# A streaming encoder step in float32: squares, routing products and expert loads re-cut

### Which function is being tuned?

```python
def trunk_layer(x, ...):
    xn = rmsnorm(x, norm1_w)
    proj = xn @ w_in                       # 2048 x 15376, then split
    y_r = rglru_branch(...)                # 16 blocks, conv of 4, scan
    hm = mlstm_sequence(...)               # 8 heads of 256
    hm = hm * lax.rsqrt(jnp.mean(hm * hm, axis=-1, keepdims=True) + EPS)   # by head
    y_m = hm * mlstm_norm_w * sigmoid(og)
    mix = sigmoid(mg_r) * (y_r @ w_proj_rnn) + sigmoid(mg_m) * (y_m @ w_proj_mlstm)
    x = x + mix @ w_out
    x = x + hier_moe(rmsnorm(x, norm2_w), ...)
    return x

def hier_moe(x, ...):                      # one group of 4, two experts in it, of 16 experts
    for e in range(16):
        hdn = silu(xf @ w_g[e]) * (xf @ w_u[e])      # 2048 -> 512
        out += gates[:, e:e + 1] * (hdn @ w_d[e])    # 512 -> 2048
```

### What was edited?

- Heads: VectorE adds the two halves of the squares; TensorE multiplies the sum by `ones` once.
- Norm of the rows: the squares of the last chunk of 128 columns are taken from PSUM (bank 5) into a column of their own; TensorE turns that chunk back twice (banks 5 and 4), and no longer waits for VectorE to free bank 7 first.
- Routing: `keep_warm(14)` becomes `keep_warm(4)`; the one-hot products start when the first tile's one-hot rows are there, and run first tile first, instead of waiting for all three and for the count.
- Experts: each 2 MB load becomes two of 1 MB with semaphores of their own; the first half of a slot is loaded again when the first half of its unit is used, and ScalarE waits for each half by itself.

```diff
-        SQ_GROUPS = [(0, 4), (4, 8), (8, 12), (12, 14), (14, 16)]
+        SQ_GROUPS = [(0, 4), (4, 8), (8, 12), (12, 14), (14, 15)]
...
+        def rows_bank(i):
+            return 5 if i == KD - 1 else 7
...
+            def load_half(b, e, k, c):
+                sp.dma_start(half_view(b, k, c), expert_half(e, k, c)).then_inc(slot_rest[b] if c else slot_full[b], 16)
...
             def unit(t, j, e, k):
+                b = (2 + j) % SLOTS_W
+                sp.wait_ge(halves_used, t * 12 + (j - 3))
+                load_half(b, e, k, 0)
                 sp.wait_ge(groups_done, t * 12 + (G_MOE + j - 3))
-                b = (2 + j) % SLOTS_W
-                sp.dma_start(unit_view(b, k), expert_unit(e, k)).then_inc(slot_full[b], 16)
+                load_half(b, e, k, 1)
...
-                pe.wait_ge(sq_h, h + 1)
-                for c in range(2):
-                    last = pe.matmul(bank[5][:, 0:U], ones[:, :], sq[:, c * U:(c + 1) * U], start=(c == 0), stop=(c == 1))
-                last.then_inc(pe_ss, 1)
+                pe.wait_ge(sq_added, h + 1)
+                pe.matmul(bank[5][:, 0:U], ones[:, :], sq[:, 0:U], start=True, stop=True).then_inc(pe_ss, 1)
...
-                if i > 0:
+                if 0 < i < KD - 1:
                     pe.wait_ge(x2_ready, i)
                 for a, (t, n) in enumerate(UT):
-                    last = pe.transpose(bank[7][0:n, a * P:(a + 1) * P], x2t[i % 4][:, t:t + n], ident[:, :])
+                    last = pe.transpose(bank[rows_bank(i)][0:n, a * P:(a + 1) * P], x2t[i % 4][:, t:t + n], ident[:, :])
                 last.then_inc(x2_rows, 1)
+                if i == KD - 1:
+                    for a, (t, n) in enumerate(UT):
+                        last = pe.transpose(bank[4][0:n, a * P:(a + 1) * P], x2t[i % 4][:, t:t + n], ident[:, :])
+                    last.then_inc(x2_rows, 1)
...
-            keep_warm(14)
+            keep_warm(4, 0)
+
+            def first_rows_of(b, i):
+                n = UT[i][1]
+                return pe.matmul(bank[4 + b][:, :], oh[0:n, i, :], xntok[0:n, i, b * 4 * P:(b + 1) * 4 * P],
+                                 start=(i == 0), stop=(i == 2))
 
             pe.wait_ge(xn2_ready, 3)
             pe.wait_ge(oh_ready, 1)
+            for b in range(4):
+                first_rows_of(b, 0)
+            pe.wait_ge(oh_ready, 3)
+            for b in range(4):
+                first_rows_of(b, 1)
+                first_rows_of(b, 2).then_inc(first_rows, 1)
             pe.wait_ge(count_read, 1)
-            for b in range(4):
-                for i, (t, n) in enumerate(UT):
-                    last = pe.matmul(bank[4 + b][:, :], oh[0:n, i, :], xntok[0:n, i, b * 4 * P:(b + 1) * 4 * P],
-                                     start=(i == 0), stop=(i == 2))
-                last.then_inc(first_rows, 1)
...
+            def squares_of_last():
+                act.wait_ge(x2_rows, KD)
+                for i, (t, n) in enumerate(UT):
+                    act.activation(junk2[0:n, 0:P], bank[5][0:n, i * P:(i + 1) * P], ACT.Square,
+                                   accum_out=ssq[0:n, i, 5:6]).then_inc(ss2_done, 1)
+                    act.wait_ge(ss2_done, 3 * len(SQ_GROUPS) + i + 1)
...
-                elif q >= 2:
-                    act.wait_ge(groups_done, p(12, G_MOE + q - 1))
+                else:
+                    act.wait_ge(slot_rest[s % SLOTS_W], p(32, (s // SLOTS_W + 1) * 16))
+                    if q >= 2:
+                        act.wait_ge(groups_done, p(12, G_MOE + q - 1))
...
+            def add_squares(h):
+                v.wait_ge(sq_h, h + 1)
+                v.tensor_tensor(sq[:, 0:U], sq[:, 0:U], sq[:, U:2 * U], ALU.add).then_inc(sq_added, 1)
```

More of the change, by code:

```diff
@@ L190, in build @@
         gidx = sb("gidx", [P, 2], I32)
-        SQ_GROUPS = [(0, 4), (4, 8), (8, 12), (12, 14), (14, 16)]
-        ssq = sb("ssq", [P, 3, 5])
+        SQ_GROUPS = [(0, 4), (4, 8), (8, 12), (12, 14), (14, 15)]
+        ssq = sb("ssq", [P, 3, 6])
         RTW = sb("RTW", [P, 6])
@@ L207, in build @@
         slot_full = [sem(f"slot_full{b}") for b in range(6)]
+        slot_rest = [sem(f"slot_rest{b}") for b in range(6)]
         groups_done, dve_evac, act_evac = sem("groups_done"), sem("dve_evac"), sem("act_evac")
@@ L376, in build @@
         sq_h = sem("sq_h")
+        sq_added = sem("sq_added")
         pe_ss = sem("pe_ss")
@@ L461, in build @@
         std2 = sem("std2")
-        cols_e = sem("cols_e")
         exps_e = sem("exps_e")
@@ L580, in _, with expert_half, half_view @@
                     sp.dma_start(wrt[:, :, NG:NG + NE], A["w_router_expert"][0].rearrange("(k p) n -> p k n", p=P)).then_inc(wrt_loaded, 16)
-            def expert_unit(e, k):
+            def expert_half(e, k, c):
                 if k < 4:
[L585 to L590, removed]
+                    w, h = (w_eg if k < 2 else w_eu), KD // 4
+                    r = (2 * (k % 2) + c) * h
+                    return w[:, e, r:r + h, :].rearrange("p e k n -> p (e k) n")
+                r = (k - 4) * (KE // 2) + c
+                return w_ed[:, e, r:r + 1, :].rearrange("p e k n -> p (e k) n")
+            def half_view(b, k, c):
+                return w_raw[b][:, c * HW:(c + 1) * HW].rearrange("p (k n) -> p k n", k=(KD // 4 if k < 4 else 1))
+            def load_half(b, e, k, c):
+                sp.dma_start(half_view(b, k, c), expert_half(e, k, c)).then_inc(slot_rest[b] if c else slot_full[b], 16)
             assert G_MOE % 4 == 0
@@ L594, in _ @@
                 sp.wait_ge(groups_done, G_MOE - 3 + b)
-                sp.dma_start(unit_view(b, b), expert_unit(slice(0, 1), b)).then_inc(slot_full[b], 16)
+                load_half(b, slice(0, 1), b, 0)
+                load_half(b, slice(0, 1), b, 1)
             sp.wait_ge(x2_t, KD)
-            sp.dma_start(unit_view(4, 0), expert_unit(slice(1, 2), 0)).then_inc(slot_full[4], 16)
+            load_half(4, slice(1, 2), 0, 0)
+            load_half(4, slice(1, 2), 0, 1)
             sp.wait_ge(var2, 1)
             sp.wait_ge(x2_stored, 16 * 3)
-            sp.dma_start(unit_view(5, 1), expert_unit(slice(1, 2), 1)).then_inc(slot_full[5], 16)
+            load_half(5, slice(1, 2), 1, 0)
+            load_half(5, slice(1, 2), 1, 1)
             sp.dma_start(nbf, bcast(A["norm_f_w"])).then_inc(nbf_loaded, 16)
@@ L638, in _ @@
                 wait_apart(sp, rounds_ready, slot_full[b], n * (NPAIR * 2 * 16) + LOADS_MOE[b] * 16)
+                wait_apart(sp, rounds_ready, slot_rest[b], n * (NPAIR * 2 * 16))
             wait_apart(sp, rounds_ready, y_stored, n * (NPAIR * 32))
@@ L902, in route_and_turn, with keep_warm @@
                     last.then_inc(logits, 1)
-                if i > 0:
+                if 0 < i < KD - 1:
                     pe.wait_ge(x2_ready, i)
                 for a, (t, n) in enumerate(UT):
-                    last = pe.transpose(bank[7][0:n, a * P:(a + 1) * P], x2t[i % 4][:, t:t + n], ident[:, :])
+                    last = pe.transpose(bank[rows_bank(i)][0:n, a * P:(a + 1) * P], x2t[i % 4][:, t:t + n], ident[:, :])
                 last.then_inc(x2_rows, 1)
-            def keep_warm(count):
+                if i == KD - 1:
+                    for a, (t, n) in enumerate(UT):
+                        last = pe.transpose(bank[4][0:n, a * P:(a + 1) * P], x2t[i % 4][:, t:t + n], ident[:, :])
+                    last.then_inc(x2_rows, 1)
+            def keep_warm(count, b):
                 for _ in range(count):
-                    pe.matmul(bank[4][:, 0:P], ones[:, :], before[:, :], start=True, stop=True)
+                    pe.matmul(bank[b][:, 0:P], ones[:, :], before[:, :], start=True, stop=True)
             for i in range(KD):
@@ L922, in _ @@
             route_and_turn(KD - 1)
-            keep_warm(12)
+            keep_warm(12, 0)
             pe.wait_ge(var2, 1)
-            keep_warm(20)
+            keep_warm(20, 0)
             pe.wait_ge(chosen, 1)
@@ L934, in _ @@
             for j, (_, m) in enumerate(UT):
-                last = pe.matmul(bank[6][:, 0:NE], ones[0:m, :], picked[0:m, j, :], start=(j == 0), stop=(j == 2))
+                last = pe.matmul(bank[3][:, 0:NE], ones[0:m, :], picked[0:m, j, :], start=(j == 0), stop=(j == 2))
             last.then_inc(count_mm, 1)
-            keep_warm(14)
+            keep_warm(4, 0)
[3 more added lines that the diff above has]
+                                 start=(i == 0), stop=(i == 2))
             pe.wait_ge(xn2_ready, 3)
             pe.wait_ge(oh_ready, 1)
-            pe.wait_ge(count_read, 1)
-            for b in range(4):
-                for i, (t, n) in enumerate(UT):
-                    last = pe.matmul(bank[4 + b][:, :], oh[0:n, i, :], xntok[0:n, i, b * 4 * P:(b + 1) * 4 * P],
-                                     start=(i == 0), stop=(i == 2))
-                last.then_inc(first_rows, 1)
+            for b in range(4):
[4 more added lines that the diff above has]
```

(31 more changed lines are left out.)

### Where does the old version spend its time?

One profiled execution on the slowest core, in us unless ns is written; L12 is line 12 of the kernel. 1 busy time (PEld: TensorE's weight loads), 2 busy tenths in 40 slices (PEclk: granted clock), 3 DMA queues, 4 the chain that ended last, 5 costly groups with the idle time before them and its releaser, 6 DMA issues.

```text
span 1872.6 us, 27903 instructions
## 1 busy us (share of the span) xinstructions
PE 1788.5 (96%) x11547; PEld 1585.2 (85%) x11547; DVE 1198.6 (64%) x1392; ACT 1017.1 (54%) x1027; POOL 193.4 (10%) x201
## 2 busy tenths in 40 slices
PE   6999999999999999999999999999999999889894
PEld 6998998999999999999999999998567666666662
DVE  5764635637655555664344355454799999899994
ACT  5334645653443443454333433433689888888883
POOL 4001011000000000000000000000222132202140
PEclk9999999999999999999999999999999999999997
DMA  8555554555555555556566686557899999999983
GB/s 206 159 159 139 158 152 132 157 135 136 135 138 151 150 141 139 156 139 170 158 167 171 161 218 168 158 135 271 305 420 416 422 414 422 403 411 401 382 356 115
DMA packets 382044, 417.93 MB, mean 223 GB/s; under 512 B 15561, under 2 KB 362533, under 8 KB 366739
## 3 DMA queue, kind: packets, MB, share of 16 engines
q1 hardware_dynamic: 372505, 390.42, 63.5%
q0 software_dynamic: 7472, 17.78, 3.4%
q10 hardware_dynamic: 1968, 8.27, 1.3%
HBM read 406.67 MB, written 17.72 MB: 227 GB/s over the span
## 4 chain that ended last, share of the span: by engine, by line
PE 75%; DVE 9%; DMA 7%; issue 6%; ACT 3%; POOL 1%; SPq 0%; DVEq 0%; POOLq 0%; ACTq 0%
PE bank L672 17%; PE bank L674 17%; PE bank L673 17%; DVE w_low L1893 5%; DMA ring<-in_w_exp_down 4%; PE bank L730 2%; PE bank L851 2%; PE bank L852 2%; PE bank L853 2%; PE bank L1000 2%; PE bank L1002 2%; PE bank L1001 2%; ACT w_high L1314 1%; DMA ring<-in_w_exp_up 1%; DVE xs L1904 1%
## 5 line engine op out<-in xcount | busy, mean ns | idle before, releaser
L1474 DVE TENSOR_TENSOR low<-ring,high 128x2048 fp32r<-128x2048 f32 x172 | 394.2, 2292 | 534.3 <-ACT high L1086 533.9
L672 PE MATMUL bank<-x_high,high 128*128 128x288 f32 (+1 forms) x2160 | 649.9, 301 | 0.0
L674 PE MATMUL bank<-x_high,low 128*128 128x288 f32 (+1 forms) x2160 | 642.6, 298 | 0.0
L1086 ACT ACTIVATE high<-ring 128x2048 fp32r<-128x2048 f32 x172 | 329.4, 1915 | 517.4 <-DMA ring<-in_w_in 315.9
L673 PE MATMUL bank<-x_low,high 128*128 128x288 f32 (+1 forms) x1904 | 564.2, 296 | 0.0
L672 PEld LDWEIGHTS bank<-x_high,high 128*128 128x128 f32 x2160 | 406.3, 188 | 8.8 <-issue 7.7
L674 PEld LDWEIGHTS bank<-x_high,low 128*128 128x128 f32 x2160 | 405.8, 188 | 0.0
L673 PEld LDWEIGHTS bank<-x_low,high 128*128 128x128 f32 x1904 | 357.9, 188 | 0.4
L1893 DVE TENSOR_TENSOR w_low<-ring,w_high 128x2048 fp32r<-128x2048 f32 x128 | 287.3, 2285 | 15.3 <-ACT w_high L1314 14.9
L1314 ACT ACTIVATE w_high<-ring 128x2048 fp32r<-128x2048 f32 x128 | 242.1, 1922 | 35.0 <-DMA ring<-in_w_exp_up 19.8
L973 PE MATMUL bank<-w_high,xs 128*128 128x512 f32 x512 | 208.5, 407 | 21.1 <-DVE w_low L1893 14.4
(11 more groups left out here) (373 smaller groups left out, 2319.5 us busy)
## 6 DMA issues: line engine op xcount, KB each, us to landing
ring<-in_w_in SPq DMA_DIRECT2D x120, 1024.0 KB, 5.7
ring<-in_w_exp_up SPq DMA_DIRECT2D x32, 2048.0 KB, 20.3
ring<-in_w_exp_down SPq DMA_DIRECT2D x30, 2048.0 KB, 18.1
OG<-in_w_exp_gate SPq DMA_DIRECT2D x15, 2048.0 KB, 20.3
XG<-in_w_exp_gate SPq DMA_DIRECT2D x15, 2048.0 KB, 19.7
ring<-in_w_proj_rnn SPq DMA_DIRECT2D x20, 1024.0 KB, 5.9
ring<-in_w_proj_mlstm SPq DMA_DIRECT2D x16, 1024.0 KB, 6.0
ring<-in_w_out SPq DMA_DIRECT2D x16, 1024.0 KB, 5.9
```

What stands on the lines that cost most here:

```text
L672: pe.matmul(dst, hi[:, k, :], rhs_high(k), start=(k == 0), stop=False)
L674: last = pe.matmul(dst, lo[:, k, :], rhs_high(k), start=False, stop=(k == KD - 1))
L1086: act.activation(high[n % 4], raw[n % 4], ACT.Copy).then_inc(t_split, 1)
L1474: v.tensor_tensor(low[n % 4], raw[n % 4], high[n % 4].bitcast(F32), ALU.subtract).then_inc(t_rest, 1)
```

### How long did it take before?

| | |
|---|---|
| Time, median of 3 runs | 1873.56 us (1871.7 to 1875.1) |
| Profiled execution, its own time | 1874.17 us |
| Its span | 1872.6 us, 27903 instructions |
| PE busy | 1788.5 us (96%) |
| DVE busy | 1198.6 us (64%) |
| ACT busy | 1017.1 us (54%) |
| HBM | 227 GB/s over the span |

### Faster or slower?

The edit hardly moved the run time (-0.37%).

| | before | after |
|---|---|---|
| Median, 6 runs each | 1874.17 us (1871.7 to 1875.68) | 1867.39 us (1865.82 to 1868.48) |
| Ratio | | 0.9963, 95% interval 0.9953 to 0.9974 |
| Profiled execution, its own time | 1874.17 us | 1865.85 us |
| Its span | 1872.6 us | 1864.1 us |
| PE busy | 1788.5 us | 1782.6 us |

A forecast was written before the change was run, and what follows sets the result against it. TensorE bounds the kernel up to routing, a chain through all engines in routing, loads and VectorE together in the experts. Terms 4 + 0.5 + 2.2 + 1.9 + 1.5 less 1.6 give 8.5 us, so 1865 us, range 1859 to 1871.

The forecast's parts named there:

- the full gain of the one-hot start with free halves: Fast end of the range, 1859 us: one-hot products gain the full 3.7 us and split expert loads cost nothing.
- no gain in the expert stage: Slow end of the range, 1871 us: the expert stage gives nothing or loses a little.
- Heads: half of four records a head, 4 us: Heads: half of the four records of products on ones goes, about 0.5 us for each of eight heads, 4 us.
- Norm: 0.5 us: Norm before routing: taking the last chunk's squares out of PSUM spares about 0.5 us of the chain.
- One-hot products start sooner, which gains 2.2 us once the part that the low clock takes is paid: Routing: one-hot products start at most 3.7 us sooner, partly at half rate at clock 0.50, so 2.2 us counted.
- First reload 1.9 us sooner: Experts: the first reload's first half goes out about 1.9 us sooner, so a saturated queue ends sooner by that.
- Halves earn 3.4 us and 96 more transfers cost 1.6 us: Experts: gains of 1.9 us (first reload) and 1.5 us (last pair), less 1.6 us for added transfers, estimated 0.01 to 0.03 each.
- The 1.5 us that I had counted for the last pair of experts: Last expert pair: ScalarE idles 2.90 us for 2 MB; first half lands 2.5 us sooner, counted as 1.5 us.
- The strongest rival, halves slowing full loads by 3% and costing 14 us: Experts: saturated loads slow 3% over some 480 us, 14 us against 7 saved, about 1880 us; any slower outcome 0.06.

### Why was the prediction nearly right, and what it got wrong?

The change made the kernel 6.9 us faster, ratio 0.9963 (0.9953 to 0.9974). Forecast were 1865 us and a gain of 8.5 us in the sum. Measured were 1867.39 us, inside the range of 1859 to 1871 us. Two parts of about equal size are the main cause. The first is one float32 product on ones in place of two in each of eight heads, in a stretch where TensorE is never idle: with that alone the kernel took 1870.24 us against 1873.3, 3.2 us less (0.9983, 0.9974 to 0.9992). The second is the expert loads in halves: alone they gained 2.2 us (0.9988, 0.9979 to 0.9997), and on top of the rest 3.4 us, since the change with whole loads gained 3.6 us (0.9981, 0.9972 to 0.999). The new norm and routing code alone measured nothing (1.0001, 0.9992 to 1.001). Measured alone, the three parts add up to 5.2 us of the 6.9 (3.2 plus 2.2 less 0.2); what is missing is within the intervals.

The ends of the range were wider than the terms named for them: the full gain of the one-hot start with free halves adds up to 11.6 us, or 1862 us, and no gain in the expert stage to 6.7 us, or 1867 us.

- **Heads: half of four records a head, 4 us.** Right. The traces show 0.53 us a head between the first and the last head, 4.2 us for eight, and the times 3.2 us. VectorE's addition in the first head ended about 1.9 us before TensorE used it, and TensorE was idle ahead of none of these products.
- **Norm: 0.5 us.** Too small in the trace. From the last products of the routing logits to the ranking it was 11.2 us with the old norm, in four traces, and 10.1 to 10.2 us with the new one, in four traces. One reason is that TensorE no longer waits for VectorE to free its bank (0.78 us idle in the kernel before). The times don't show that this 1.1 us arrives: norm and routing alone measured 1.0001 (0.9992 to 1.001). Whether it is lost in the expert stage (513.9 us there against 513.3) or in the spread of runs stays open.
- **One-hot products start sooner, which gains 2.2 us once the part that the low clock takes is paid.** This is the step that failed. I took the stretch of low clock in the one trace of before as fixed in time and let the products run into the end of it. The start did come 3.6 us sooner after the ranking than in that trace (4.9 for 8.4 us), and 2.0 us sooner than in three other traces of the old routing code (6.9 us). But the low clock now lay on the useful products, which took 13.98 us for 11.83. The 14 constant products, of which the change removes ten, had been taking the low clock for them. And the one trace of before was a poor measure: from ranking to first expert product it has 23.1 us, while three other kernels with the same routing code have 21.6, and the three with the new code and unfilled gaps 21.5 to 22.2. So the net is 1.0 to 1.6 us against that one trace, and nothing against the other three (0.1 us gained to 0.6 us lost), where I counted 2.2 us. Taking fillers out also opened a second gap, 0.6 to 1.7 us long, ahead of the one-hot products. In all three traces with it the low clock lasted about 6.8 us; with the fillers it lasted about 3.4 us in three of four. Since the fourth had the long stretch without a second gap, the second gap isn't shown to be its cause. The mean granted clock of the whole execution was 0.9914 over 47 executions of the kernel before and 0.9907 over 28 with the new routing code and unfilled gaps; by my estimate from these means that is some 2.6 us more of low clock on the average. With TensorE's two gaps filled by 12 more constant products the clock stayed at 1.00 and 19.6 us were left.
- **First reload 1.9 us sooner.** Right as to the time of issue: it goes out 2.3 us after the first expert product in the changed kernel (1326.93 after 1324.60), against 4.1 us before. What this alone is worth at the end wasn't measured.
- **Halves earn 3.4 us and 96 more transfers cost 1.6 us.** The net of 1.8 us was near the measured 2.2 us for halves alone, but that is luck: both terms were mis-sized, and the errors cancelled. Splitting the loads and not using it cost 5.4 us (1.0029, 1.002 to 1.0039), 0.056 us for each added transfer, where I had counted 0.01 to 0.03, a size that no row of the kernel before had shown. So the earlier issue and the earlier wait together earn about 7.6 us, the 5.4 plus the 2.2, each of them known to about 1.8 us. The 1.5 us that I had counted for the last pair of experts was too much by itself: ScalarE's wait there went from 2.90 to 2.08 us, with a new one of 0.55 us behind it. I had counted the earlier reload at the first slot alone and the earlier wait at the last pair alone, while every one of the six slots is reloaded and read that way in each pair. The earlier reload shows where slots come free late, from about 1593 to 1717 us: with whole loads the queues moved 402 and 404 GB/s in the two windows there, with loads split and not used 393 and 406, with the halves used 414 and 410. How the 7.6 us divide between issue and wait wasn't tried.
- **The strongest rival, halves slowing full loads by 3% and costing 14 us.** The mechanism is real and less strong: 412 to 415 GB/s in the early windows of the changed kernel, against 417 to 420, about 1.2%. What it left out is that the split also pays.

Each added transfer brought 16 packets of under 512 bytes. The Trainium skill, page "DMA: Bandwidth & Descriptors", section "Why a DMA increments its semaphore by 16 and not by 1", states that each engine that takes part ends with a strongly ordered write to the semaphore; the count of 1536 more small packets for 96 transfers agrees. Which share of the 5.4 us those writes are, no run here shows.

### What carries over to other kernels?

Count products on constants as full work wherever TensorE is never idle: adding two operands first on an engine that has time for it halves them, and here 3.2 of the 4.2 us arrived. Before removing filler products, look at the granted clock over the useful ones behind them, in more than one trace; a filler may be what absorbs the low clock, and filling gaps of about a microsecond was worth more in these traces (2.1 us) than the earlier start. Splitting a load costs something on a full queue: here it paid when both the slot's reload and its reader used the first piece early, and cost 5.4 us when neither did. One without the other wasn't tried.

### What did the runs show of the hardware?

- A gap in TensorE's work of about 1.35 us ahead of light products was followed by a low clock in all seven traces with the gap, for about 3.4 us in three and 6.8 us in four. Both lengths came up with the same routing code, and the longer one moved the first expert product by 1.5 us there (23.1 us from the ranking for 21.6).
- Cutting 96 transfers of 2 MB into two of 1 MB each, with the same bytes, added 144 packets for each added transfer, 16 of them small and 128 of 8 KB or more, so that the same bytes go in more and smaller packets. It lowered the rate on full queues from 417 to 420 GB/s to 412 to 415 GB/s.
